# A decoder layer on eight cores: k packed ahead of q, the first gate step inside the last attention steps, and loads and copies at other times

## The chip, the cores and the metric

The kernel runs one inference step of a decoder layer on the 8 cores of one Trainium2 chip. Every core works on its own prompt chunk of 2048 tokens and its own 16 samples of 8 tokens, and the cores exchange nothing. The time is the device time in microseconds of the slowest core, the median over runs. TensorE (PE) multiplies matrices, VectorE (DVE), ScalarE (ACT) and GpSimd (POOL) work elementwise, and SyncE (SP) mostly issues transfers; GpSimd and ScalarE issue transfers as well.

## The reference

```python
h = x @ w_in + b_in            # split: A: q,k,v,z_a; B groups g=0..2: q,k,v; z_b; gates g_a, g_b
q, k = rope(q), rope(k)        # first quarter of each head of 64, both mixers
o_a = banded_attention(q_a, k_a, v_a, 127, sink)        # 16 q heads, 2 k/v heads
for g, (win, dil) in enumerate(((128, 1), (512, 4), (2048, 16))):
    o_g, lse_g = banded_attention(fold(q_g, dil), fold(k_g, dil), fold(v_g, dil), win // dil)
o_b = sum_g softmax_g(lse_g) * o_g                      # 8 q heads, 4 k/v heads
y_a, y_b = o_a * silu(z_a), o_b * silu(z_b)
m = sigmoid(g_a) * (y_a @ w_br_a) + sigmoid(g_b) * (y_b @ w_br_b)
y = LayerNorm(alpha * x + m @ w_out)
```

The samples do the same at position 16384, against caches of 128, 128, 512 and 2048 rows. Their outputs include the caches moved on by 8 rows, so each core also copies its caches from one place of DRAM to another.

## The kernel before

**Pieces.** The attention part is a list of 434 pieces. A piece is half of a projection: 8 matmuls of 512 columns (`L576`), or 16 of 256 for k and v of A or for a z (`L598`). The groups follow each other: B2 (dilation 16, pieces 0 to 99), B1 (100 to 175), B0 (176 to 279), A (280 to 433). A group is a list of tiles of 128 tokens; a halo tile gives k and v alone, a full tile q as well. `make_plan` writes the whole order down: it puts each other step at a piece number with a rank, and every engine walks the same list and takes its own part. So the order on each engine is fixed by these numbers, and TensorE does attention steps between the pieces.

**A tile's path.** TensorE projects into two PSUM banks in turn (`p_acc`). VectorE adds the bias (`L920`) into `kvf` (3 buffers) or `qf` (one). GpSimd's step `R` rotates k and q (`rope`, `L1200` to `L1204`) and casts them into `qkb`, one buffer for q and k, and v into `vt` (`L1179`, `L1182`, `L1185`). TensorE transposes k and then q, four blocks at a time (`T`, `L624`), VectorE copies k (`kT`), ScalarE q (`qT`). A unit is one score product (`QK`, `L633` for A), exp on ScalarE (`L834`), mask on VectorE (`L954`) and the product with v and with ones (`PV`, `L654`). A half tile of A has two units; then VectorE and ScalarE finish it: sum of denominators, ln, exp, product, product with z (`FIN`, `FINL`, `FINY`, `L1038` to `L1065`).

**Samples.** The cached rows come as units: a load of a block into `cbk` by GpSimd (`CL`), a product (`CQ`, `L670`), exp, mask and PV (`CP`). Several buffers of `cbk` are shared between the groups, so a load waits for the unit that used its place.

**Queues.** GpSimd issues, in its own program order between its casts, the x tiles (`xt`), all weights and the cache blocks; SyncE issues biases, stores of k and v, the x tiles of A (kept in DRAM as `xs`) and `xg`; ScalarE issues the copies of the caches (`bg_copy`, 80 large and 32 small): in the attention one large and one small for each four pieces from piece 298 on, the rest in the gates.

**Gates and output.** `pe_output` has 80 gate steps, 16 column blocks by 5 token groups of 512 or 384 tokens. A step is 16 + 16 matmuls for the two gates, 8 for y_a and 4 for y_b, with the block's weights in `wch` (two buffers). The first step's gate matmuls (`G0`, `L610`) stand in the attention's list in four parts; the rest of it follows the last PV. PSUM banks of even steps are the attention's `p_acc`, `p_tr` and `p_cu`, of odd steps its `p_st` (two), `p_ot` and `p_den`. The output product (`p_o`, `L747`) with its LayerNorm follows.

## Time and profile before

| | us |
|---|---|
| median of 3 runs (2015.87 to 2022.57) | 2017.37 |
| the profiled execution | 2012.15 |
| its span, slowest core (6) | 2010.6 |
| spans of the eight cores | 1990.0 to 2010.6 |
| TensorE busy | 1888.7 (94%) |
| VectorE, ScalarE, GpSimd busy | 829.1, 541.1, 553.5 |

A row of a timeline reads: start in us from the start of the span, duration, engine, line, operation and tiles, how many instructions stand together, and in brackets how long the engine had been idle before and what ended it. Matmuls in a timeline overlap by a little. The granted clock is a share of 2.4 GHz; 0.50 is 1.2 GHz. The cores 0, 2, 4 and 6 have spans of 2007.4 to 2010.6 us, the others of 1990.0 to 1992.9.

### The profile page before, as it was taken

What the parts mean: (1) busy time and instruction counts of PE and PEld (TensorE: products, weight loads), DVE (VectorE), ACT (ScalarE), POOL (GpSimd) and SP (SyncE); (2) the same over time, 40 slices, a digit from 0 to 9 for tenths busy, and PEclk for the clock granted to TensorE, in tenths of its full rate; (3) what the DMA queues carried; (4) which work ended last, traced back from release to release, by engine and by line L of the source; (5) the groups of instructions that cost most, each with busy time, mean ns of one, the idle gap of its engine ahead of it and who ended that gap; (6) DMA issues with size and microseconds to landing.
All of it is one profiled execution on the core that took longest, in us unless ns stands there. A gap on an engine that the chain in (4) does not pass through costs nothing.

```text
span 2010.6 us, 34407 instructions; the slowest of 8 cores (1990.0 to 2010.6 us)
## 1 busy us (share of the span) xinstructions
PE 1888.7 (94%) x12005; PEld 986.8 (49%) x12150; DVE 829.1 (41%) x1388; ACT 541.1 (27%) x816; POOL 553.5 (28%) x1176
## 2 busy tenths in 40 slices
PE   5899999999989979899997899999999999999997
PEld 1344444445555545555553455555555554544443
DVE  0344445554445425566664211111111111139877
ACT  0333332223434425455555211111111111100000
POOL 3455565554433432222231111111111111100000
PEclk9999999999999989999998899999999999999999
DMA  9868799779885757776527266557655653596632
GB/s 165 141 118 155 123 169 170 130 131 188 169 168 121 145 108 169 166 187 170 149 56 251 75 165 157 136 146 186 171 144 144 163 150 78 106 266 213 237 115 84
DMA packets 77574, 305.93 MB, mean 152 GB/s; under 512 B 17632, under 2 KB 36960, under 8 KB 66656
## 3 DMA queue, kind: packets, MB, share of 16 engines
q0 software_dynamic: 30384, 124.57, 37.9%
q10 hardware_dynamic: 3584, 89.27, 15.2%
q1 hardware_dynamic: 43440, 89.89, 13.8%
q8 instruction: 102, 1.67, 0.4%
q14 instruction: 64, 0.52, 0.1%
HBM read 383.82 MB, written 131.60 MB: 256 GB/s over the span
## 4 chain that ended last, share of the span: by engine, by line
PE 80%; DMA 9%; issue 3%; ACT 3%; POOL 2%; DVE 2%; ACTq 0%; DVEq 0%; POOLq 0%; SPq 0%
PE p_acc L576 23%; PE p_o L747 12%; PE p_ga L707 11%; PE p_gb L712 11%; PE p_ma L723 6%; PE p_acc L598 5%; DMA cbk<-ck_b 4%; PE p_mb L728 3%; PE p_ot L654 2%; PE p_tr L624 2%; DMA xT<-xt 2%; PE p_den L654 1%; DMA wch<-wch 1%; PE p_st L638 1%; ACT biasKV L775 1%
## 5 line engine op out<-in xcount | busy, mean ns | idle before, releaser
L576 PE MATMUL p_acc<-w,xT 128*128 128x512 bf16 (+1 forms) x2709 | 625.3, 376 | 41.5 <-DMA w<-w_b2kv 16.5
L576 PEld LDWEIGHTS p_acc<-w,xT 128*128 128x128 bf16 x2800 | 258.6, 99 | 310.4 <-issue 85.8
L1086 DVE TENSOR_TENSOR tA<-p_ma,sa 128x384 f32<-128x384 f32 (+1 forms) x80 | 48.9, 611 | 545.6 <-PE p_ma L723 545.6
L707 PE MATMUL p_ga<-xg,wch 128*128 128x384 bf16 (+1 forms) x1264 | 246.4, 348 | 3.0 <-DMA wch<-wch 3.0
L712 PE MATMUL p_gb<-xg,wch 128*128 128x384 bf16 (+1 forms) x1264 | 244.8, 347 | 0.0
L747 PE MATMUL p_o<-wo,mT 128*128 128x512 bf16 x1066 | 233.7, 379 | 2.2 <-DVE tB L1089 1.1
L834 ACT ACTIVATE PT<-p_st 128x1024 bf16<-128x1024 f32 x165 | 168.0, 1018 | 180.9 <-PE p_st L638 119.0
L598 PE MATMUL p_acc<-xT,w 128*128 128x256 bf16 x1536 | 183.1, 275 | 0.0
L1227 POOL TENSOR_TENSOR mo<-tA,tB 128x384 bf16<-128x384 f32 (+1 forms) x64 | 68.0, 1062 | 416.5 <-DVE tB L1089 416.5
L707 PEld LDWEIGHTS p_ga<-xg,wch 128*128 128x128 bf16 x1264 | 124.0, 98 | 112.7 <-issue 5.6
L954 DVE TENSOR_TENSOR PT<-PT,maskt 128x1024 bf16<-128x1024 bf16 x165 | 124.4, 754 | 128.1 <-ACT PT L834 126.5
L712 PEld LDWEIGHTS p_gb<-xg,wch 128*128 128x128 bf16 x1264 | 123.7, 98 | 108.2
L747 PEld LDWEIGHTS p_o<-wo,mT 128*128 128x128 bf16 x1088 | 106.4, 98 | 129.4 <-issue 1.2
L598 PEld LDWEIGHTS p_acc<-xT,w 128*128 128x128 bf16 x1536 | 146.5, 98 | 26.9 <-issue 9.1
L870 ACT ACTIVATE sa<-p_ga,bfm_sb 128x384 f32<-128x384 f32 (+1 forms) x80 | 49.8, 623 | 362.0 <-PE p_ga L707 362.0
L1200 POOL TENSOR_TENSOR rt<-kvf,cs_sb 128x64 f32<-128x64 f32 (+1 forms) x90 | 28.5, 317 | 426.4 <-PE p_tr L624 391.5
L920 DVE TENSOR_TENSOR kvf<-p_acc,biasKV 128x512 f32<-128x512 f32 (+1 forms) x90 | 57.2, 636 | 122.2 <-PE p_acc L576 114.5
L874 ACT ACTIVATE sbg<-p_gb,bfm_sb 128x384 f32<-128x384 f32 (+1 forms) x80 | 49.8, 623 | 183.0 <-PE p_gb L712 183.0
L816 ACT ACTIVATE qT<-p_tr 128x512 bf16<-128x512 f32 x85 | 51.3, 603 | 157.8 <-PE p_tr L624 157.7
L654 PE MATMUL p_ot<-PT,vt 128*64 128x256 bf16 (+1 forms) x528 | 79.6, 317 | 7.7 <-DVE PT L954 4.1
L920 DVE TENSOR_TENSOR qf<-p_acc,biasQ 128x512 f32<-128x512 f32 x85 | 58.7, 690 | 47.1 <-PE p_acc L576 36.4
L654 PE MATMUL p_den<-PT,ones 128*64 128x256 bf16 (+1 forms) x528 | 76.0, 303 | 0.0
(121 smaller groups left out, 1973.2 us busy)
## 6 DMA issues: line engine op xcount, KB each, us to landing
sst_b<-cache_b ACTq DMA_DIRECT2D x64, 1020.0 KB, 7.8
xT<-xt POOLq DMA_DIRECT2D x73, 512.0 KB, 9.0
wch<-wch POOLq DMA_DIRECT2D x16, 1408.0 KB, 15.1
hs<-xo SPq DMA_DIRECT2D x17, 1024.0 KB, 8.5
cbk<-ck_b POOLq DMA_DIRECT2D x16, 1024.0 KB, 13.9
y<-hs SPq DMA_DIRECT2D x16, 1024.0 KB, 6.8
sst_b<-cache_b ACTq DMA_DIRECT2D x16, 1008.0 KB, 7.3
xs<-xT SPq DMA_DIRECT2D x17, 512.0 KB, 11.7
```

The lines of the kernel that those rows point to most:

```text
L576: mm = e.matmul(p_acc[st["bank"]][:, 0:st["w"]], lhsT=xT[n % 4][:, k, :], rhs=wslot[st["slot"]][:, k, 0:st["w"]], start=(k == 0), stop=(k ...
L598: mm = e.matmul(p_acc[st["bank"]][:, j * 256:(j + 1) * 256], lhsT=wslot[st["slot"]][:, k, cw * 128:(cw + 1) * 128], rhs=xall[:, s0:s0 + 2, ...
L654: mm = e.matmul(ptile[64 * e2:64 * e2 + 64, cp * w:cp * w + w], lhsT=lhs, rhs=rhs, start=(st["b"] == 0 and cp == 0), stop=True, skip_group ...
L707: mm = e.matmul(pg[s][0][:, 0:nn], lhsT=w[:, k, :], rhs=x[:, :, k, :], start=(k == 0), stop=(k == 15))
L712: mm = e.matmul(pg[s][1][:, 0:nn], lhsT=w[:, 16 + k, :], rhs=x[:, :, k, :], start=(k == 0), stop=(k == 15))
L723: mm = e.matmul(pg[s][2][:, 0:nn], lhsT=w[:, 32 + k, :], rhs=y, start=(k == 0), stop=(k == 7))
L728: mm = e.matmul(pg[s][3][:, 0:nn], lhsT=w[:, 40 + k, :], rhs=yb[:, k, n0:n0 + nn], start=(k == 0), stop=(k == 3))
L747: mm = e.matmul(po[b][:], lhsT=mT[n % 2][:, k, tl * 128:(tl + 1) * 128], rhs=wo[cg][:, k, :], start=(k == 0), stop=(k == 15))
L834: e.activation(out=PT[st["u"] % 2][:], in_=p_st[:], func=AF.Exp, scale=SCALE).then_inc(exped, 1)
L920: e.tensor_tensor(out=dst, in0=p_acc[st["bank"]][:, 0:st["w"]], in1=bias, op=ALU.add).then_inc(acc_free[st["bank"]], 1)
L954: e.tensor_tensor(out=pt, in0=pt, in1=m, op=ALU.mult).then_inc(masked, 1)
L1227: e.tensor_tensor(out=mo[r % 3][:, 0:nn] if n else mT[0][:, c, :], in0=tA[s][:, 0:nn], in1=tB[s][:, 0:nn], op=ALU.add).then_inc(m_rdy, 1)
```

## The change

1. GpSimd rotates k without waiting for the transposes of the tile before, then casts k, which has a count of its own (`packed_k`), then v; rotation and cast of q follow. The transpose of k waits for `packed_k`, that of q for `packed`.
2. The cos/sin table comes in two parts, that of the first nine tiles ahead of the bias, the rest after the third part of the q weights. The masks are issued without a wait, and `qbd` is zeroed by VectorE.
3. The second half of the z weights of A (`za1`) is issued 6 pieces later, and the cache units of B0 start 2 pieces later; units of A get other places in `cbk` and a longer lead.
4. The copies of the caches start at piece 330 instead of 298 (20 large and 20 small ones in the attention instead of 28 and 28), and in the gates one is issued at each step of the blocks 1 to 14, not at four of five.
5. `wch0` lies on tiles that are free after B0, and is loaded at piece 400, not after the last store of k and v.
6. The whole first gate step, in seven parts, stands among the last attention steps; transposes and units of the last two tiles stand earlier. The second gate step waits for the last exp ahead of its first matmul and for the last read of `p_ot` and `p_den` ahead of its third product; the wait for the last y is the fourth step's.
7. In the output, sixteen semaphores become two.

```diff
@@ make_plan: last tile, first gate step @@
+        if t is tiles[-1]:
+            i -= 2
...
+        if t in tiles[-2:]:
+            i = t["tr_at"][1] + 2
...
-            cur = i + 4
+            cur = i + (3 if t is tiles[-1] or t is tiles[-2] and hf else 4)
...
@@ make_plan: cache units, z weights @@
-    spread(a0 + 10, a0 + 62, [("B0", s) for s in range(0, NSAMP, 2)])
+    spread(a0 + 12, a0 + 62, [("B0", s) for s in range(0, NSAMP, 2)])
...
+        if nm == "A":
+            return (s % 4, 2 + s % 4 / 2, 2 + s % 4 / 2 + 0.5)
...
-            lead = 12 if nm == "B2" else 9
+            lead = {"B2": 12, "B1": 9, "B0": 11, "A": 16}[nm]
...
-          ("za1", 1, G["A"], G["B0"]["p_end"] + 2, G["B0"]["tiles"][-1]["p"][-1])]
+          ("za1", 1, G["A"], G["B0"]["p_end"] + 8, G["B0"]["tiles"][-1]["p"][-1])]
...
-    for h in range(4):
-        put(len(pieces) + 1 + h, -1, op="G0", h=h, t=tiles[-1])
+    for h in range(7):
+        put(len(pieces) + h, 2.7, op="G0", h=h, t=tiles[-1])
+    put(a0 + 120, 8, op="WG", t=tiles[-1])
...
@@ SBUF: places of wch (wch0_at: zTB, zTsB, sampNB, sampDB and the first 4096 bytes of cbk) @@
-        wch = [sb("wch0", [128, 44, 128], BF16, R6 + 17408), sb("wch1", [128, 44, 128], BF16, R7)]
+        wch = [sb("wch0", [128, 44, 128], BF16, wch0_at), sb("wch1", [128, 44, 128], BF16, hs_at)]
...
@@ pe_attention @@
                 elif op == "G0":
...
+                    elif h == 4:
+                        e.wait_ge(tr_free, plan["count"]["tr"])
+                        e.wait_ge(y_done, G["A"]["tiles"][2 + 9]["units"][0]["y"])
+                    elif h == 5:
+                        e.wait_ge(ya1_in[0], 16)
+                    elif h == 6:
+                        e.wait_ge(c_fin, C_A)
...
                     if st["j0"] is None:
-                        e.wait_ge(packed, n + 1)
+                        e.wait_ge(packed_k, n + 1)
                         src = [g["nq"] + 128 * c for c in range(g["nch"])]
                     else:
+                        e.wait_ge(packed, n + 1)
                         src = [128 * (st["j0"] + j) for j in range(4)]
...
@@ pe_output @@
-                if it == 0:
-                    e.wait_ge(tr_free, plan["count"]["tr"])
-                    e.wait_ge(c_fin, C_A)
+                if it == 1:
+                    e.wait_ge(exped, plan["count"]["u"])
+                else:
+                    e.wait_ge(sa_rdy, it - 1)
...
                 if it == 1:
                     e.wait_ge(fin_dve, units[-1]["fd"])
+                if it == 3:
                     e.wait_ge(y_done, n_y)
...
@@ act_attention, act_output: copies @@
-                    if a0 + 18 <= piece < a1 - 24:
+                    if a0 + 50 <= piece < a1 - 24:
...
-                if n < 4 and 1 <= c < 15 and big:
+                if 1 <= c < 15 and big:
...
-                    e.wait_ge(y_done, n_y)
+                    e.wait_ge(cq_done, C_A)
...
@@ dve_program @@
+            e.memset(qbd[:], 0.0).then_inc(qbd_zero, 1)
...
@@ pool_attention @@
+                elif op == "WG":
+                    e.wait_ge(y_done, b0_sfin["y"])
+                    e.dma_start(out=wch[0][:], in_=wch_d[0].rearrange("p (k n) -> p k n", k=44)).then_inc(wch_in[0], 16)
...
+                    e.wait_ge(acc_free[t["p"][0]["bank"]], t["p"][0]["use"] + 1)
+                    if n == CS0:
+                        e.wait_ge(cs_in, 32)
+                    rope(e, t, kv[:, 0:nk], 0, nhk)
                     if n:
                         e.wait_ge(tr_full, tr_last[n - 1] + 1)
...
+                    e.wait_ge(roped, t["k_roped"])
+                    e.tensor_copy(out=qkb[:, nq:nq + nk], in_=kv[:, 0:nk]).then_inc(packed_k, 1)
+                    if t["kv_before"] is not None:
+                        e.wait_ge(pv_done, t["kv_before"] + 1)
+                    op_ = e.tensor_copy(out=vt[:, t["kv"], 0:nk], in_=kv[:, nk:2 * nk])
                     if t["full"]:
...
-                        e.tensor_copy(out=qkb[:, 0:nq], in_=qf[:, 0:nq])
...
+                        op_ = e.tensor_copy(out=qkb[:, 0:nq], in_=qf[:, 0:nq])
+                    op_.then_inc(packed, 1)
...
@@ pool_program @@
-            e.wait_ge(mask_in, 16)
-            e.dma_start(out=maskt[:, 0:M_ID], in_=masks_d[:, 0:M_ID]).then_inc(mask_in, 16)
-            e.memset(qbd[:], 0.0).then_inc(qbd_zero, 1)
+            e.dma_start(out=maskt[:, 0:M_ID], in_=masks_d[:, 0:M_ID]).then_inc(mask2_in, 16)
...
-            e.dma_start(out=wch[0][:], in_=wch_d[0].rearrange("p (k n) -> p k n", k=44)).then_inc(wch_in[0], 16)
...
@@ sp_program @@
+            e.dma_start(out=cs_sb[:, 0:CS0], in_=cs_d[:, 0:CS0]).then_inc(cs_in, 16)
             sp_bias(e, G["B2"])
-            e.wait_ge(w_in[0][2], 16)
-            e.dma_start(out=cs_sb[:], in_=cs_d).then_inc(cs_in, 16)
...
+            e.wait_ge(cs_in, 16)
+            e.wait_ge(w_in[1][2], 16)
+            e.dma_start(out=cs_sb[:, CS0:], in_=cs_d[:, CS0:]).then_inc(cs_in, 16)
```

What the tables of numbers do to the order shows at three places.

On GpSimd, a full tile of B2, before (`kvf` k and v, `qf` q in f32, `qkb` both in bf16):

```order
L1200 TENSOR_TENSOR rt_83<-kvf_81,cs_sb 128x64 [waits tr_full,acc_free1]
L1201 TENSOR_TENSOR rt_84<-kvf_81,cs_sb 128x64
L1203 TENSOR_TENSOR kvf_81<-rt_83,rt_84 128x4x8 [waits roped]
L1204 TENSOR_TENSOR kvf_81<-rt_83,rt_84 128x4x8
L1200 TENSOR_TENSOR rt_83<-qf,cs_sb 128x128 [waits acc_free0]
L1201 TENSOR_TENSOR rt_84<-qf,cs_sb 128x128
L1203 TENSOR_TENSOR qf<-rt_83,rt_84 128x8x8 [waits roped]
L1204 TENSOR_TENSOR qf<-rt_83,rt_84 128x8x8
L1179 CAST qkb<-qf 128x512 [waits roped]
L1182 CAST qkb<-kvf_81 128x256
L1185 CAST vt<-kvf_81 128x256
```

and now:

```order
L1237 TENSOR_TENSOR rt_83<-kvf_81,cs_sb 128x64 [waits acc_free1]
L1238 TENSOR_TENSOR rt_84<-kvf_81,cs_sb 128x64
L1240 TENSOR_TENSOR kvf_81<-rt_83,rt_84 128x4x8 [waits roped]
L1241 TENSOR_TENSOR kvf_81<-rt_83,rt_84 128x4x8
L1212 CAST qkb<-kvf_81 128x256 [waits tr_full,roped]
L1215 CAST vt<-kvf_81 128x256
L1237 TENSOR_TENSOR rt_83<-qf,cs_sb 128x128 [waits acc_free0]
L1238 TENSOR_TENSOR rt_84<-qf,cs_sb 128x128
L1240 TENSOR_TENSOR qf<-rt_83,rt_84 128x8x8 [waits roped]
L1241 TENSOR_TENSOR qf<-rt_83,rt_84 128x8x8
L1221 CAST qkb<-qf 128x512 [waits roped]
```

k's rotation has lost its wait for `tr_full`, k's and v's casts stand ahead of q's rotation, and `packed` is counted by q's cast, not by v's.

On GpSimd at the end of B0, before (`w_za` z weights of A, `ck_b` cache blocks of B0):

```order
L1137 DMA w_54<-w_za 128x2048 [waits acc_full1]
L1137 DMA w_54<-w_za 128x2048
L1137 DMA w_55<-w_za 128x2048 [waits acc_full1]
L1137 DMA w_54<-w_za 128x2048
L1137 DMA w_55<-w_za 128x2048
L1137 DMA w_54<-w_za 128x2048
L1137 DMA w_55<-w_za 128x2048
...
L1137 DMA w_55<-w_za 128x2048
L1164 DMA cbk<-ck_b 128x512 [waits cp_done] x2
```

and now:

```order
L1169 DMA w_54<-w_za 128x2048 [waits acc_full1]
L1169 DMA w_54<-w_za 128x2048 x3
...
L1199 DMA cbk<-ck_b 128x512 [waits cp_done] x2
L1169 DMA w_55<-w_za 128x2048 [waits acc_full1]
L1169 DMA w_55<-w_za 128x2048
...
L1169 DMA w_55<-w_za 128x2048 x2
L1199 DMA cbk<-ck_b 128x512 [waits cp_done] x2
```

The first two cache blocks stood behind eight parts of weights and now stand behind four; the second two stand behind all eight.

On TensorE at the end of the attention, before (`p_ga` and `p_gb` the gates of the first step, `p_ma` its y_a product):

```order
L610 MATMUL p_ga<-xg_59,wch_106 128x512 [waits wch_in0,xg_in0,acc_free0,acc_free1]
L610 MATMUL p_ga<-xg_59,wch_106 128x512 x7
L633 MATMUL p_st<-qT_92,kT 128x512 [waits tr_free,exped]
L633 MATMUL p_st<-qT_92,kT 128x512
L624 MATMUL p_tr<-maskt,qkb 128x128 [waits tr_free]
L624 MATMUL p_tr<-maskt,qkb 128x128 x3
L610 MATMUL p_ga<-xg_59,wch_106 128x512 x8
...
L654 MATMUL p_ot<-PT_88,vt 64x512 [waits masked]
L654 MATMUL p_den<-PT_88,ones 64x512
...
L723 MATMUL p_ma<-accD,wch_106 128x512 [waits wch_in0,tr_free,c_fin,y_done,ya1_in0]
L723 MATMUL p_ma<-accD,wch_106 128x512 x3
```

now, at the same place:

```order
L667 MATMUL p_st<-qT_93,kT 128x512 [waits tr_free,exped]
L667 MATMUL p_st<-qT_93,kT 128x512
L633 MATMUL p_ga<-xg_59,wch_109 128x512 [waits wch_in0,xg_in0,acc_free0]
L633 MATMUL p_ga<-xg_59,wch_109 128x512 x15
L688 MATMUL p_ot<-PT_88,vt 64x512 [waits masked]
L688 MATMUL p_den<-PT_88,ones 64x512
L688 MATMUL p_ot<-PT_88,vt 64x512
L688 MATMUL p_den<-PT_88,ones 64x512
L667 MATMUL p_st<-qT_93,kT 128x512 [waits tr_free,exped]
L667 MATMUL p_st<-qT_93,kT 128x512
L633 MATMUL p_gb<-xg_59,wch_109 128x512 [waits acc_free1]
L633 MATMUL p_gb<-xg_59,wch_109 128x512 x7
```

and behind the last score product:

```order
L644 MATMUL p_mb<-accN,wch_109 128x512 [waits c_fin]
L644 MATMUL p_mb<-accN,wch_109 128x512 x3
L688 MATMUL p_ot<-PT_88,vt 64x512 [waits masked]
L688 MATMUL p_den<-PT_88,ones 64x512
L688 MATMUL p_ot<-PT_88,vt 64x512
L688 MATMUL p_den<-PT_88,ones 64x512
L738 MATMUL p_ga<-xg_60,wch_109 128x384 [waits xg_in1,exped]
L738 MATMUL p_ga<-xg_60,wch_109 128x384 x15
L743 MATMUL p_gb<-xg_60,wch_109 128x384 x16
```

The gate parts have moved behind one more score product and are longer; y_a and y_b products of the first step stand ahead of the last PV, and the second step (`xg_60`) follows it at once.

## Rows read from the trace of the kernel before

**Rows 1.** Windows: length, busy PE PEld DVE ACT POOL (x), PEclk, DMA share, GB/s.
```profile
0.00:60.00 60.00, 33.20 (x105) 12.01 (x108) 5.50 (x10) 1.59 (x3) 22.82 (x54) 0.91 0.99 165
...
700.00:745.00 45.00, 33.01 (x209) 17.95 (x210) 11.84 (x25) 8.26 (x14) 11.37 (x26) 0.81 0.60 120
...
1080.00:1121.00 41.00, 21.24 (x88) 6.87 (x86) 16.14 (x26) 15.83 (x22) 0.53 (x1) 0.67 0.65 201
1121.00:1640.00 519.00, 517.68 (x2805) 276.77 (x2829) 78.54 (x129) 79.60 (x128) 78.27 (x78) 1.00 0.58 150
```

**Rows 2.** What TensorE waited for, whole span: total us, times, longest.
```profile
PE p_tr L624 <- POOL vt L1185: 16.6, 19, 4.5
...
PE p_ga L610 <- DMA wch<-wch: 8.3, 1, 8.3
```

**Rows 3.** TensorE in order of time, 0 to 75 us: start, duration, what.
```profile
25.38 8.11 PE L576 MATMUL p_acc<-w,xT 128*128 128x512 bf16 x24 [1.46 <-DMA xT<-xt]
37.96 0.37 PE L624 MATMUL p_tr<-maskt,qkb 128*128 128x128 bf16 x2 [4.47 <-POOL vt L1185]
...
52.97 7.97 PE L576 MATMUL p_acc<-w,xT 128*128 128x512 bf16 x23 [4.28 <-DMA xT<-xt]
```

**Rows 4.** GpSimd in order of time, 0 to 80 us.
```profile
35.74 0.31 POOL L1200 TENSOR_TENSOR rt<-kvf,cs_sb 128x64 f32<-128x64 f32 x1 [6.57 <-DMA cs_sb<-cs]
...
37.76 0.60 POOL L1140 DMA_DIRECT2D xT<-xt  x1
```

**Rows 5.** GpSimd, one full tile of the first group.
```profile
63.22 0.31 POOL L1200 TENSOR_TENSOR rt<-kvf,cs_sb 128x64 f32<-128x64 f32 x1 [9.34 <-PE p_tr L624]
...
67.47 0.40 POOL L1185 CAST vt<-kvf 128x256 bf16<-128x256 f32 x1
```

**Rows 6.** The chain that ended last: start, duration, what.
```profile
1775.05 10.74 PE p_o L747 x49
```

**Rows 7.** GpSimd in order of time, 690 to 765 us.
```profile
697.78 1.07 POOL L1164 DMA_DIRECT2D cbk<-ck_b  x2
```

**Rows 8.** TensorE in order of time, 690 to 765 us.
```profile
692.49 1.91 PE L576 MATMUL p_acc<-w,xT 128*128 128x256 bf16 x16 [0.99 <-DVE zTB L940]
...
707.26 3.36 PE L576 MATMUL p_acc<-w,xT 128*128 128x256 bf16 x16 [3.03 <-DMA xT<-xs]
...
722.70 0.21 PE L670 MATMUL p_cu<-qbd,cbk 128*128 128x32 bf16 x2 [4.45 <-DMA cbk<-ck_b]
...
723.84 5.35 PE L576 MATMUL p_acc<-w,xT 128*128 128x256 bf16 x23
...
735.17 0.27 PE L624 MATMUL p_tr<-maskt,qkb 128*128 128x128 bf16 x1 [3.87 <-POOL vt L1185]
```

**Rows 9.** TensorE in order of time, 830 to 850 us.
```profile
841.04 0.21 PE L670 MATMUL p_cu<-qbd,cbk 128*128 128x32 bf16 x2 [4.71 <-DMA cbk<-ck_b]
...
841.54 3.62 PE L598 MATMUL p_acc<-xT,w 128*128 128x256 bf16 x16
```

**Rows 10.** GpSimd in order of time, 805 to 815 us.
```profile
812.31 1.05 POOL L1164 DMA_DIRECT2D cbk<-ck_b  x2 [6.79 <-PE p_cu L685]
```

**Rows 11.** TensorE in order of time, 1020 to 1125 us.
```profile
1079.15 0.39 PE L633 MATMUL p_st<-qT,kT 64*128 64x512 bf16 x2
...
1101.67 0.41 PE L654 MATMUL p_ot<-PT,vt 128*64 128x512 bf16 x2 [1.41 <-DVE nsum L1039]
...
1110.80 0.64 PE L654 MATMUL p_ot<-PT,vt 128*64 128x512 bf16 x2 [2.07 <-DVE PT L954]
...
1116.67 1.49 PE L723 MATMUL p_ma<-accD,wch 128*128 128x512 bf16 x3 [4.81 <-DVE ytile L1065]
...
1120.63 2.76 PE L707 MATMUL p_ga<-xg,wch 128*128 128x384 bf16 x16
```

**Rows 12.** The page, transfers issued: KB each, us from issue to landing.
```profile
wch<-wch POOLq DMA_DIRECT2D x16, 1408.0 KB, 15.1
```

**Rows 13.** ScalarE in order of time, 1060 to 1125 us.
```profile
1082.46 0.59 ACT L816 ACTIVATE qT<-p_tr 128x512 bf16<-128x512 f32 x1
```

More of the change, by code:

```diff
@@ L36 @@
 XT0 = {"f16": 0, "f4": 33, "nat": 54}
-NXT = 72
+NXT, CS0 = 72, 9
 NKV = 6
@@ L520, in build_program @@
         samp_tile = plan["samp"]
+        b0_sfin = next(st for st in steps if st["op"] == "SFIN" and st["t"] is samp_tile["B0"])
         bg_big = [("B2", s, 8 + 510 * k, 510) for s in range(NSAMP) for k in range(4)] + [("B1", s, 8, 504) for s in range(NSAMP)]
@@ L602, in pe_attention @@
                 elif op == "G0":
-                    which, half = divmod(st["h"], 2)
-                    if st["h"] == 0:
+                    h, n0, nn = st["h"], *gate_groups[0]
+                    if h == 0:
                         e.wait_ge(wch_in[0], 16)
@@ L607, in pe_attention @@
                         e.wait_ge(acc_free[0], plan["use"][0])
+                    elif h == 2:
                         e.wait_ge(acc_free[1], plan["use"][1])
[L609 to L612 removed]
+                    elif h == 4:
[5 more added lines that the diff above has]
+                        e.wait_ge(c_fin, C_A)
+                    if h < 4:
+                        which, half = divmod(h, 2)
+                        for k in range(8 * half, 8 * half + 8):
+                            mm = e.matmul(pg[0][which][:], lhsT=wch[0][:, 16 * which + k, :], rhs=xg[0][:, :, k, :], start=(k == 0), stop=(k == 15))
+                        if half:
+                            mm.then_inc(g_full[which][0], 1)
+                    elif h < 6:
+                        for k in range(4 * (h - 4), 4 * (h - 4) + 4):
+                            y = ya0[:, k, n0:n0 + nn] if k < 4 else ya1[:, k - 4, n0:n0 + nn]
+                            mm = e.matmul(pg[0][2][:, 0:nn], lhsT=wch[0][:, 32 + k, :], rhs=y, start=(k == 0), stop=(k == 7))
+                        if h == 5:
+                            mm.then_inc(g_full[2][0], 1)
+                    else:
+                        for k in range(4):
+                            mm = e.matmul(pg[0][3][:, 0:nn], lhsT=wch[0][:, 40 + k, :], rhs=yb[:, k, n0:n0 + nn], start=(k == 0), stop=(k == 3))
+                        mm.then_inc(g_full[3][0], 1)
                 elif op == "T":
@@ L756, in out_order @@
                 for cg, tl in order:
-                    yield dict(n=n, cg=cg, tl=tl, tile=t0 + tl, b=no % 8, u=no // 8, last=(cg == 3))
+                    yield dict(n=n, cg=cg, tl=tl, tile=t0 + tl, no=no, b=no % 8, u=no // 8, last=(cg == 3))
                     no += 1
```

77 lines of the change are left out of this document (33 added, 44 removed).

## The prediction, made before the changed kernel ran

> **What bounds the kernel now.** I read the windows by stage first, then what TensorE waits for, then the timelines around its long waits. In the gate stage (1121 to 1640 us) TensorE is busy 517.68 of 519 us at granted clock 1.00, so nothing is to be won there [rows 1]. The losses lie ahead of it. Between 700 and 745 us it is busy 33.01 of 45 us at a mean clock of 0.81, and between 1080 and 1121 us 21.24 of 41 us at 0.67 [rows 1]. In the list of waits stand 16.6 us for the rows that GpSimd packs (19 waits) and 8.3 us for the first gate weights [rows 2]. What counts is therefore when a buffer or a transfer arrives, not how busy the other engines are. I price each part on the slowest core of the profiled execution and add up.
>
> **Prologue: cos and sin in two parts, masks and zeroing moved.** The first transpose stood 4.47 us behind the packing, which itself had stood 6.57 us behind the cos/sin table; a little later a tile of x came 4.28 us late [rows 3, 4]. The part for nine tiles is an eighth of the table and is now issued first; `qbd` is zeroed on VectorE, which waits for its first sums then. So TensorE can pass the transpose where the 8.11 us block ends, at 33.5 us instead of 37.96 [rows 3]. But what it needs next is the x tile at 52.97. GpSimd issues that load at 37.76 [rows 4]. It will issue it some 10 us sooner, yet the load stands in one queue behind the q weights and the masks, and the transfer engines are busy 0.99 of the time in this stretch [rows 1]. The wait moves from the transpose to the x tile. The gain lies between 0 (the tile lands as before) and 4.5 us (the whole transpose wait); I take 1, since what ends last here is a transfer in a full queue.
>
> The Trainium skill ("DMA: Bandwidth & Descriptors", Issuing engines are not separate DMA queues) says that transfers issued by different engines run on the same 16 transfer engines and interleave. By that rule the larger part of the table, though SyncE issues it, still takes its share from the x tile, and this term would be near 0 and the sum 52. The busy share of 0.99 agrees with it.
>
> **Rows of k packed first.** A full tile of the first group takes GpSimd from 63.22 to 67.87 us: rotation of k and of q, then the casts of q, k and v, and all of it starts only when the last transpose of the tile before is through [rows 5]. Every transpose waited for the last cast. Now k's rotation needs no such wait, k's cast comes next, and the transpose of k waits for it alone. That of q stands at least one piece later (8 matmuls of 10.74/49 = 0.219 us, 1.75 us [rows 6]), and q's packing ends no later than before, for it is the same work in another order, with k's rotation ahead of the wait. Of the 16.6 us, 4.47 are the prologue's and 3.87 those at 735 us, priced below; 17 waits with 8.3 us are left, half a microsecond each. I take 7.5. Bounds: 8.3, and 5 if every third tile meets such a half microsecond at q's transposes instead. The v cast now stands ahead of q's rotation and waits for an old PV; with six k/v buffers that PV is several tiles old, so I price it at 0. Were it late, q's packing and so the next tile would wait behind it.
>
> **z weights and first cache units later (700 to 745 us).** Before, eight parts of z weights go into GpSimd's queue in a row, then two cache blocks at 697.78 us [rows 7]; TensorE waits 4.45 us for them until 722.70, and 3.03 us for an x tile until 707.26 [rows 8]. Each wait is followed by the low clock level: 16 matmuls take 3.36 instead of 1.91 us, 23 take 5.35 instead of 2.75 (23/16 of 1.91) [rows 8]. Counted so over all matmuls until 742 us the slow clock costs 1.45 us after the first wait and 5.5 after the second. At 735.17 a transpose waits 3.87 us for the packing, which had waited for the transposes just ahead. After the change the cache blocks stand behind four parts of weights and are wanted two pieces later, and the x tile shares the engines with half of the weights. All of it together is 3.03 + 1.45 + 4.45 + 0.42 (the second block) + 5.5 + 3.87 = 18.7 us. I leave 1 us for the x tile and 0.3 for k's cast: 17.4. Bounds: 18.7, and 8 if only the packing wait and some 4 us of the rest go. New behind this: the later half of the z weights, wanted at piece 298, near 728 us. Issued near 705, it has over 20 us; the two cache blocks behind twice the weights needed 25 [rows 7, 8].
>
> **Copies of the caches start 32 pieces later.** 28 large copies stood in the attention, now 20; the gates take 60 instead of 52. At 841.04 us TensorE waits 4.71 us for a cache block issued at 812.31, and runs the next 16 matmuls in 3.62 instead of 1.91 us [rows 9, 10]. That load is issued at piece 326, and the copies now begin at piece 330, so it runs nearly alone. The stall with its slow clock is 4.71 + 1.7 + 0.8 (the PV and the 16 matmuls behind) = 7.2 us. The units of A get a longer lead on paper, but the first cannot go ahead of piece 338 and is wanted at 346, one piece less than before. I take 6; bounds 0 (the stall moves to that unit) and 7.2. The cache stalls between 570 and 690 us keep their orders and stay.
>
> **The first gate step among the last attention steps.** From the end of the last projection at 1079.15 to the second gate step at 1120.63 lie 41.5 us [rows 11]. In them: 8.3 us for the gate weights [rows 2], PVs that follow each other every 3.04 us (1101.67 to 1110.80, three of them) with little in between, and 4.81 us for the last finish [rows 11]. Now `wch0` has a place of its own and is loaded some 34 pieces ahead; such loads land in 15.1 us [rows 12]. One attention unit more stands ahead of the last projection, the 44 matmuls of the gate step (9.6 us at 0.219) fill the gaps between the rest, and the second step starts on banks that wait for the last exp only. Behind 1079.15 are left 5 score products and one transpose (2.0), 6 PVs (0.56 each, 3.4) and 9.6, together 15.0. On top come 2.6 us until ScalarE's copy, which ended at 1083.05, lets the next tile's score product start [rows 13]; 1 us for the last PV; and 2 us that the unit moved ahead costs, for ScalarE then has a sigmoid of four steps, an exp and a copy for every 4.9 us of TensorE. That gives 20.6: the second step starts at 1099.8 and the gain is 21. Bounds: 26.5 (only the work), and 17.6, if all six PVs keep 3.04 us each and the same 5.6 us come on top. The wait for the last `ytile` falls on the fourth step, 21 us of matmuls later, which I take as cover; gone, it would cost the rest of that chain, some 4.8 us as now.
>
> **The sum.** 1 + 7.5 + 17.4 + 6 + 21 = 53 us. The profiled execution took 2012.15 us with a span of 2010.6, so one like it would take 1959. The median of the runs before lies 5.2 us above it, and I carry that over: 1964. The output stage keeps its instructions with fewer semaphores: 0.
>
> **Rivals.**
> 1. The waits of 700 to 850 us move rather than go. For it: one queue on GpSimd, and 8 pieces of lead for the first unit of A under the copies, where nine were 4.71 us short before. Against: half of the weights leave the queue, and the copies start behind the load that stalled. The two terms then give 9 instead of 23.4: 1978.
> 2. The tail is bound by the chain of exp, mask, PV and finish. For it: 3.04 us a PV [rows 11]. Against: in VectorE's new order the next mask stands ahead of the finish's second half. With PVs at 3.04 us and half of the gate step's 9.6 us again for a low clock the gain is 13 instead of 21: 1972.
> 3. Slower: the gate stage becomes bound by transfers, with five large copies a column block instead of four. A block has 5 steps of 44 matmuls, 220; by 2805 in 519 us that is 40.7 us, its weights land in 15.1 [rows 12], and the transfer engines are busy 0.58 at 150 GB/s [rows 1]. A copy of 1.04 MB adds 26 GB/s, some 0.10. It decides only when a load takes over 40.7 us; at 45.7 each of 12 blocks loses 5 us, which cancels all the rest: 2024. No row brings it near.
> 4. More than forecast: x lands sooner (4.5) and the tail is pure work (26.5): 1955.
>
> **Chances and range.** Forecast 60%, rival 1 13%, rival 2 15%, rival 4 8%; 4% for rival 3 or a cover that I misread. What a measurement of this kernel can tell from no change is about 0.3% (6 us). Faster 0.95, same 0.02, slower 0.03. The likeliest case has 1956 to 1972; the range reaches up to take in rivals 1 and 2: 1950 to 1983.
>
> **What would show it.** In the windows, 1080 to 1100 us busy near 0.8 at clock 1.00, and 700 to 745 above 0.93. The packing: its 17 small waits gone and none above 1 us behind q's packing. The prologue: no wait at the first transpose, and one of about 9 us for the x tile. Wrong would be a wait for z weights, for cache blocks near piece 346, for `ya` in the first gate step, or for `wch` in the gates.

## The result: 1 per cent faster, less than half of the gain forecast

Runs that a disturbance of the chip made longer are left out of every comparison here. The kernel after took 1996.6 us (median of 4 runs, 1992.9 to 1999.8), the kernel before, on the same chip, 2017.4 (median of 3). The ratio of the means is 0.989, 95% interval 0.986 to 0.992: 21 to 22 us gained where 53 were forecast. 1996.6 lies outside the range of 1950 to 1983. The sign was right, the size was not.

To see where the time went I read, on all eight cores of one profiled execution of each kernel, when VectorE adds the bias to the k/v rows of certain tiles (counted from the start) and when it forms certain gate products. A step between two such marks, mean of eight cores, in us:

| step | before | after | change | forecast |
|---|---|---|---|---|
| start to 7th tile | 74.5 | 77.1 | +2.6 | -1 |
| 7th to 61st tile | 444.8 | 437.2 | -7.6 | -7.5 |
| 61st to 73rd tile | 170.9 | 171.1 | +0.2 | 0 |
| 73rd to 79th tile (some 700 to 790 us) | 120.6 | 104.7 | -15.9 | -17.4 |
| 79th to 85th tile (790 to 920) | 132.2 | 130.1 | -2.1 | -6 |
| 85th to 90th tile | 98.5 | 97.7 | -0.8 | 0 |
| 90th tile to 2nd gate step | 75.3 | 58.2 | -17.1 | -21 |
| 2nd to 6th gate step | 33.5 | 33.1 | -0.4 | 0 |
| 6th to 80th gate step | 602.1 | 627.5 | **+25.4** | 0 |

Ahead of the 6th gate step the change gains 41.2 us, and the gates give 25.4 back. The rows of the table add up to a gain of 16 us; between the slowest cores it is 19.3 (2010.6 to 1991.3), since the cores of even number were the slower ones before and gained more. TensorE's waits on the slowest core of the profiled execution after (core 4; total us, times, longest) name what for:

```profile
PE p_ga L738 <- DMA wch<-wch: 21.3, 3, 11.8
PE p_acc L589 <- DMA w<-w_b2kv: 18.4, 4, 12.5
PE p_acc L589 <- DMA xT<-xt: 9.8, 3, 5.9
PE p_cu L704 <- DMA cbk<-ck_b: 6.0, 2, 3.1
...
PE p_acc L589 <- DMA w<-w_b2q: 4.9, 3, 2.0
```

The 16.6 us for the packing [rows 2] are gone from this list altogether. In place of 8.3 us for the first gate weights [rows 2], and one wait of 3.0 us for later ones, stand three waits for later ones. Every core has such waits, 15.0 to 27.4 us in 3 to 6 of them. The windows of the same core (columns as in [rows 1]):

```profile
700.00:745.00 45.00, 43.19 (x410) 29.51 (x411) 18.99 (x47) 20.67 (x40) 17.22 (x35) 1.00 0.54 105
...
1080.00:1100.00 20.00, 19.95 (x110) 10.61 (x110) 4.90 (x9) 4.86 (x9) 3.84 (x4) 1.00 0.54 121
...
1120.00:1640.00 520.00, 501.21 (x2686) 265.97 (x2708) 75.05 (x124) 76.50 (x123) 73.22 (x73) 0.98 0.92 168
```

700 to 745 us is busy at 0.96 and clock 1.00 (before 0.73 and 0.81, [rows 1]). But the gates, where the transfer engines' share was 0.58 at 150 GB/s, now have 0.92 at 168, and TensorE stands 19 us. In TensorE's timeline of the gates the two longest waits are

```profile
1314.87 6.24 PE L738 MATMUL p_ga<-xg,wch 128*128 128x512 bf16 x16 [5.59 <-DMA wch<-wch]
...
1451.08 6.40 PE L738 MATMUL p_ga<-xg,wch 128*128 128x512 bf16 x16 [11.85 <-DMA wch<-wch]
```

Behind each, 16 matmuls that take 3.62 us elsewhere take 6.24 and 6.40, at the lower clock (granted 0.50 and 0.52): a wait of 5.6 us costs 8.2. On GpSimd, which issues the load of the next gate weights, the timeline ahead of the longer one reads

```profile
1419.60 1.00 POOL L1264 TENSOR_TENSOR mo<-tA,tB 128x384 bf16<-128x384 f32 x1 [25.87 <-DMA m_s<-mo]
1420.54 0.57 POOL L1250 DMA_DIRECT2D wch<-wch  x1
```

This load was due 40.44 us after the one at 1359.98 (the distance of two such loads in the kernel before), at 1400.4, and went out 20 us late: GpSimd stood behind the store of a gate product, since there are only three `mo` buffers. The waits of GpSimd for such stores, which the kernel before does not have:

```profile
POOL mo L1264 <- DMA m_s<-mo: 75.4, 5, 25.9
```

So two things come together. Weights issued in time land late (30.3 us, before 15.1 [rows 12]), and some are issued late. The late landing comes first: on core 4 the loads issued from 1108.85 us on, a block apart, land after 20.9, 30.1, 37.8, 38.3 and 39.1 us. A load issued in time has 38.6 us before TensorE wants it. On core 0 one that was issued in time, at 1218.06, is the first to miss that:

```profile
wch<-wch POOLq DMA_DIRECT2D x1, 1408.0 KB, 39.8
...
1258.13 3.61 PE L738 MATMUL p_ga<-xg,wch 128*128 128x512 bf16 x16 [1.50 <-DMA wch<-wch]
```

That wait is short. At the long ones, from 5 us up, the load was also issued late. Both have one root, the traffic. For 1220 to 1506 us (seven blocks, 286 us) the view of transfers gives, first for the kernel before (core 6): queue, packets, MB, share; then what was issued, KB each and median us to landing

```profile
q10 hardware_dynamic: 912, 29.25, 32.4%
q0 software_dynamic: 1008, 10.09, 21.1%
q1 hardware_dynamic: 4464, 5.18, 7.2%
...
sst_b<-cache_b ACTq DMA_DIRECT2D x28, 1020.0 KB, 7.6
wch<-wch POOLq DMA_DIRECT2D x7, 1408.0 KB, 15.1
hs<-xo SPq DMA_DIRECT2D x2, 1024.0 KB, 19.8
```

and for the kernel after (core 4)

```profile
q10 hardware_dynamic: 1040, 33.40, 55.0%
q0 software_dynamic: 961, 9.73, 28.0%
q1 hardware_dynamic: 4288, 5.06, 7.2%
...
sst_b<-cache_b ACTq DMA_DIRECT2D x29, 1020.0 KB, 16.0
...
wch<-wch POOLq DMA_DIRECT2D x7, 1408.0 KB, 30.3
hs<-xo SPq DMA_DIRECT2D x2, 1024.0 KB, 43.9
m_s<-mo SPq DMA_DIRECT2D x19, 96.0 KB, 20.6
```

q10 is ScalarE's queue with the copies, q0 GpSimd's with the weights. A seventh more bytes in q10 take 1.7 times the share: a copy's packets took 3.3 us of all 16 engines before (0.324 x 286 / 28) and 4.9 now (0.550 x 286 / 32). I read a share that grows faster than the bytes as transfer engines that wait for something behind them; no run takes this apart.

### The profile page after: what moved, and what is told of

Same layout as the page of the kernel before. It is cut to its first block, busy times and chain, and to the rows that moved or that the text cites. A ratio compares the mean times of both kernels' runs of the same rounds, so it can differ in the third digit from the quotient of the medians.

```text
span 1991.3 us, 34563 instructions; the slowest of 8 cores (1971.4 to 1991.3 us)
## 1 busy us (share of the span) xinstructions
PE 1886.9 (95%) x12005; PEld 984.3 (49%) x12150; DVE 825.3 (41%) x1389; ACT 540.3 (27%) x816; POOL 549.3 (28%) x1175
## 3 DMA queue, kind: packets, MB, share of 16 engines
q0 software_dynamic: 30384, 124.57, 40.2%
q10 hardware_dynamic: 3584, 89.27, 21.2%
q1 hardware_dynamic: 43584, 89.89, 14.1%
## 4 chain that ended last, share of the span: by engine, by line
PE 79%; DMA 11%; ACT 4%; issue 3%; DVE 2%; POOL 1%; ACTq 0%; DVEq 0%; POOLq 0%; SPq 0%
PE p_acc L589 26%; PE p_o L778 12%; PE p_ga L738 10%; PE p_gb L743 9%; PE p_acc L611 5%; PE p_ma L754 5%; DMA wch<-wch 4%; DMA m_s<-mo 4%; PE p_ot L688 2%; DMA xT<-xt 2%; PE p_mb L759 2%; PE p_tr L658 2%; PE p_den L688 2%; PE p_st L672 1%; ACT biasKV L806 1%
## 5 line engine op out<-in xcount | busy, mean ns | idle before, releaser
L738 PE MATMUL p_ga<-xg,wch 128*128 128x384 bf16 (+1 forms) x1264 | 252.9, 355 | 21.4 <-DMA wch<-wch 21.3
L985 DVE TENSOR_TENSOR PT<-PT,maskt 128x1024 bf16<-128x1024 bf16 x165 | 119.7, 726 | 111.8 <-ACT PT L865 110.4
L1212 POOL CAST qkb<-kvf 128x256 bf16<-128x256 f32 (+1 forms) x90 | 37.7, 419 | 214.3 <-PE p_tr L658 209.8
```

The lines of the kernel that those rows point to most:

```text
L738: mm = e.matmul(pg[s][0][:, 0:nn], lhsT=w[:, k, :], rhs=x[:, :, k, :], start=(k == 0), stop=(k == 15))
L985: e.tensor_tensor(out=pt, in0=pt, in1=m, op=ALU.mult).then_inc(masked, 1)
```

## The experiments

Theory A: the fifth large copy in each column block of the gates makes the transfers of a block fill its time, and that costs the 25 us. Rivals: another edit (the new places of `wch`, `mT` and `hs`), or the mere number of copies and the lack of a step without one.

**b5: the kernel before with this edit alone.**

```diff
-                if n < 4 and 1 <= c < 15 and big:
+                if 1 <= c < 15 and big:
```

> The kernel before with one condition changed: in the gates a large copy is issued at each step, five a column block instead of four (all 52 are then out after some 10 blocks). Theory A (the transfers of a block no longer fit): a large copy takes 7.4 to 7.8 us, five are 37 to 39, and the block's weights alone take 10.4, together 47 to 49 us against 40.7 us of matmuls; each of ten blocks should overrun by some of that, TensorE waits for wch 15 to 30 us in all, and the kernel is slower by 15 to 25 us than before (2032 to 2042). Theory B (the gates got slower by the new places of the weights or the new waits of the second step): nothing changes here, 2017.

Measured: 2039.8 us, ratio to before 1.010 (1.008 to 1.011). From the 6th to the 80th gate step 620.8 instead of 602.1 us; the slowest core's list of waits (core 3) has

```profile
PE p_ga L707 <- DMA wch<-wch: 23.5, 5, 9.5
```

and GpSimd waits 81.6 us for stores to `m_s`. The one line does it, in the old places of all buffers. It costs 18.7 us where the gates of the kernel after lose 25.4; with 52 copies instead of 60 it lasts 10 blocks instead of 12, some 2 us a block in both.

**s45 and s90: five copies of fewer rows.** The changed kernel; every copy in the gates moves 4/5, or 9/10, of its rows, and the rest of those rows is left out.

```diff
-                    bg_copy(e, big.pop(0))
+                    nm_, s_, r_, n_ = big.pop(0)
+                    bg_copy(e, (nm_, s_, r_, n_ * 4 // 5))     # s90: n_ * 9 // 10
```

> The changed kernel, five copies a block as in it, but each copy of the gate stage carries four fifths of its rows (the last fifth of the rows is not copied), so a block moves what four full copies do. If bytes decide: 5 x 6.2 + 10.4 = 41 us fits about in 40.7, the waits for wch are mostly gone, and the time is 1971 to 1978. If the missing pause after the fifth step decides (one copy on each step, none left out), it stays near 1996.

> The changed kernel with five copies per column block of 9/10 of the rows each; the last tenth of the rows copied in the gates is left out. With 4/5 the gates took 600.4 us, with all rows 627.5 (means of eight cores, from the 6th to the 80th gate step). Theory of a threshold (copies and gate weights must land within the 40.7 us of a block, and only what exceeds it stalls): the loss stays under half of 27 us, gates 604 to 612. Rival in proportion to the bytes above 4/5: 613 to 615. Rival that any fifth copy's last part collides with the weights: over 618.

Measured: s45 1966.9 us (ratio 0.975, 0.973 to 0.976), gates 600.4. s90 1967.4 us (0.974, 0.972 to 0.977), gates 600.5. So neither the number of copies nor the missing pause counts, the bytes do, and not in proportion: at 4/5 and 9/10 nothing is lost, at 10/10 27 us. For s45 I had expected 1971 to 1978 us, for s90 gates of 604 to 612; both lost less. In s90 the share is as high as in the kernel after, yet everything is in time (core 1, same stretch as above):

```profile
q10 hardware_dynamic: 1136, 33.77, 52.8%
q0 software_dynamic: 1008, 10.09, 29.4%
...
sst_b<-cache_b ACTq DMA_DIRECT2D x29, 918.0 KB, 12.4
wch<-wch POOLq DMA_DIRECT2D x7, 1408.0 KB, 27.5
```

The weights need 27.5 us, nearly as long as in the kernel after, and TensorE waits 2.5 us for weights in all, where the kernel before had 3.0: no load of this core takes over 32.8 of the 38.6 us that it may take. GpSimd waits only 8.5 us for stores, so it issues all loads but one in time. All queues of the stretch moved 44.8 MB before (157 GB/s) and 49.2 in s90 (172). All rows without a stall would be 33.77/0.9 = 37.5, and with the rest 52.9 MB or 185 GB/s. The eight cores of the kernel after moved 164 to 177 GB/s in this stretch, those of b5 168 to 176. Single stretches of 80 us had more, up to 189 and 196, so this is what the mix reaches over several blocks and not a bound for every moment. 185 is above it.

The same in traffic of HBM: a copy from HBM to HBM goes by it twice, and GpSimd's loads are read as f32, twice their size in SBUF. For the whole kernel before this rule gives 518 MB (2 x 89.27 + 2 x 124.57 + 89.89), and the profile's own account is 384 MB read and 132 written. For 1220 to 1506 us it gives (2 x 29.25 + 2 x 10.09 + 5.2)/286 = 293 GB/s before and 324 in s90. Core 4 of the kernel after had 319 while it stalled and core 3, the fastest there, 335; all rows without a stall would want 351.

The Trainium skill ("DMA: Bandwidth & Descriptors", Specifications) puts the limit of a core on HBM near 358 GB/s. The trace fits a limit of about that size and does not place it: 351 wanted over 286 us was too much although it is below 358, the busiest 80 us (core 1 of b5, 1380 to 1460) had 356, and loads alone ran above it for 17 us (377 GB/s, core 6 before, 1085 to 1102).

How much of a long wait is late issue and how much late landing was not tried on the chip: a kernel with six `mo` buffers, which would tell them apart, has not run. By the traces each is needed: at 1451 us on core 4 a load issued 20 us sooner with the same 30.3 us would have been in time, and so would one issued as late that landed in 15.1.

**g4, g4_a18 and g4_a34: copies at four of five steps again.** The changed kernel with

```diff
-                if 1 <= c < 15 and big:
+                if n < 4 and 1 <= c < 15 and big:
...
-                    if a0 + 50 <= piece < a1 - 24:
+                    if a0 + 18 <= piece < a1 - 24:     # g4_a18; g4_a34: a0 + 34; g4: as it was
```

> The changed kernel with that condition as before: four large copies a block (four large copies are then left for the output stage). Theory A: the waits for wch but that in block 15 go, from the second to the last gate step it takes 602 us as before instead of 627.5, and the time is 1996.6 - 25 = 1971 to 1973. Theory B: the gates keep their waits, 1996.

> The changed kernel with both edits of the copies undone: they start at piece 298 again, 28 large and 28 small in the attention, 52 in the gates, four a block. If the later start is what took the cache stall near 841 us away, it comes back on the cores of even number, with 5 to 7 us: 1976 to 1980. If not, as g4: 1971 to 1973.

> The changed kernel with four of five gate steps and the copies in the attention from a0 + 34 on, with no pause: 24 large and 24 small ones there, 56 large and 8 small left for 56 steps, so the 8 small ones stand ahead of the output loads. Theory A: the stall at the cache block near 841 us returns for most (5 to 7 us) and 8 small copies cost the output stage under 8 us: 1972 to 1980. Rival (any copy left over delays hs by its own landing and more, as 16 cost 22 us): 1980 to 1986.

Measured: g4 1991.8 us (0.987, 0.985 to 0.988), g4_a18 1979.8 (0.980, 0.978 to 0.982), g4_a34 1977.6 (0.979, 0.977 to 0.981). In g4 the gates take 601.8 us, as theory A says, but the time hardly falls, which I had not expected: 72 copies were left for 56 steps, and the 16 left over go out together at the start of the output stage, ahead of its loads. From the 80th gate step to the end it then takes 272.5 instead of 247.8 us. Waits of g4 (core 0):

```profile
PE p_o L778 <- DVE hs L1128: 20.1, 2, 19.1
```

With the earlier starts 0 and 8 small copies are left over, and this is gone. In g4_a34 waits for cache blocks come back (core 0: 13.5 us in 4, after 6.0 in 2), and the 79th to 85th tile takes 134.1 instead of 130.1 us (137 to 140 on four cores, 130.1 on the others). So the later start of the copies was worth about 4 us, and it had to be paid for somewhere.

**m3: the copies closer together in the attention.** g4, and in the attention a large and a small one every third piece instead of every fourth:

```diff
-                        if piece % 4 == 0 and big:
+                        if piece % 3 == 0 and big:
...
-                        if piece % 4 == 2 and small:
+                        if piece % 3 == 1 and small:
```

> The changed kernel with copies at four of the five gate steps of a column block, as before the change, and in the attention one large copy every third piece instead of every fourth (small ones likewise), still from piece a0 + 50. So some 27 large copies go in the attention and 58 of all sizes are left for 56 gate steps, where the run with only the four steps had 72 for 56 and 16 left over. Theory A (the bytes of a column block decide in the gates, and leftover copies cost the output stage): gates 601 to 604 us, no wait for hs in the output stage, and the whole time 1966 to 1972, like the run with copies cut to four fifths (1966.9). Rival (closer copies in the attention starve the cache blocks and x tiles between 800 and 1000 us): gates 602 us but 5 to 15 us more ahead of them, 1972 to 1985.

Measured: 2018.8 us, ratio 0.999 (0.997 to 1.000). The gates take 603.3 us and nothing is left over, but the stretch from the 79th to the 90th tile takes 267.5 instead of 227.8 us. The rival had this mechanism, but at most 15 us for it instead of 40. The same limit shows in the attention: from 860 to 1040 us core 4 of m3 moves 169 GB/s at a share of 0.93, where the kernel after moves 142 at 0.67, and seven copies more make all other transfers late. A window of core 4, and its transfers from 860 to 1040 us, after:

```profile
900.00:940.00 40.00, 38.18 (x289) 23.15 (x288) 24.18 (x54) 22.76 (x39) 11.39 (x24) 1.00 0.76 169
...
sst_b<-cache_b ACTq DMA_DIRECT2D x14, 1020.0 KB, 9.7
xT<-xs SPq DMA_DIRECT2D x6, 512.0 KB, 8.4
...
ya_s<-ytile SPq DMA_DIRECT2D x9, 128.0 KB, 6.5
```

and m3:

```profile
900.00:940.00 40.00, 16.72 (x113) 9.27 (x110) 8.81 (x20) 6.55 (x11) 4.77 (x12) 0.70 0.75 175
...
sst_b<-cache_b ACTq DMA_DIRECT2D x19, 1020.0 KB, 17.6
xT<-xs SPq DMA_DIRECT2D x6, 512.0 KB, 45.7
...
ya_s<-ytile SPq DMA_DIRECT2D x6, 128.0 KB, 31.6
```

The store of a `ytile` takes 31.6 instead of 6.5 us; VectorE stands up to 26.0 us for it ahead of the next finish, and TensorE, whose PV needs the mask that VectorE applies behind that, 23.3 us. TensorE's list for this kernel (core 4) begins with

```profile
PE p_ot L688 <- DVE PT L985: 40.7, 4, 23.3
```

It names VectorE, but what ended last is a store.

**hole: a version with room everywhere.** g4, the copies in the attention from a0 + 18 on every fourth piece, but none around the cache block that TensorE waited for before at 841 us [rows 9]:

```diff
-                    if a0 + 50 <= piece < a1 - 24:
+                    if a0 + 18 <= piece < a0 + 42 or a0 + 50 <= piece < a1 - 24:
```

> The changed kernel with copies at four of the five gate steps of a block, and in the attention from piece a0 + 18 on, one large copy every fourth piece as before the change, but none from a0 + 42 to a0 + 50, around the load of the cache block that stalled TensorE at 841 us before. 26 large and 26 small copies then go in the attention, 60 are left for 56 gate steps. Theory A (what decides in any stretch is how many copies of 7.4 us stand in how much time: 4 in 40.7 us beside gate weights, one in 7 us in the attention): no stall in the gates, 4 small copies (1 to 2 us each) ahead of the output loads, and 1967 to 1975. Rival (the copies from a0 + 18 on cost the attention what they save at the end, as with one every third piece): like the run with the start at a0 + 18, 1978 to 1983.

Measured: 1972.2 us, ratio 0.976 (0.974 to 0.978), in the range that theory A gave. Gates 601.7, the 79th to 85th tile 130.1 us as in the kernel after, no wait for `hs`. So it was not the late start of the copies that took the stall at 841 us away, but the free time around that one cache block. It computes all of the reference and beats both kernels: 0.976 of the time before, where the kernel after has 0.989, and the two intervals do not meet.

**The parts one by one.** Each puts one part of the change back, in m3 or in hole. The marks up to the 79th tile lie ahead of m3's stall, so they can be read there as well.

The packing, in m3 (the rotations and casts of `R` in the order of before, and `T` waits for all of it):

```diff
-                        e.wait_ge(packed_k, n + 1)
+                        e.wait_ge(packed, n + 1)
```

> The run m3 with the rows packed as before: rotation of k and q, then casts of q, k and v, and each transpose waits for the last. The prediction's term says 7.5 us slower than m3 (5 to 8.3), in the stretch between the seventh and the 61st tile, with some 17 small waits of the transposes for GpSimd back in the list. Rival: the gain seen there came from other edits, and this is within 2 us of m3.

The second half of the z weights, in m3:

```diff
-          ("za1", 1, G["A"], G["B0"]["p_end"] + 8, ...
+          ("za1", 1, G["A"], G["B0"]["p_end"] + 2, ...
```

> The run m3 with the second half of the z weights put back two pieces behind the first half, so that eight parts stand in a row ahead of the first cache blocks of B0 again. If this is the edit that removed the stalls between 700 and 745 us, the run is 12 to 18 us slower than m3, with waits for cbk or an x tile there. Rival: the two orders of the cache units alone did it, and this is within 3 us of m3.

The cache units of B0, in hole:

```diff
-    spread(a0 + 12, a0 + 62, [("B0", s) for s in range(0, NSAMP, 2)])
+    spread(a0 + 10, a0 + 62, [("B0", s) for s in range(0, NSAMP, 2)])
...
-            lead = {"B2": 12, "B1": 9, "B0": 11, "A": 16}[nm]
+            lead = {"B2": 12, "B1": 9, "B0": 9, "A": 16}[nm]
```

> The run hole with the cache units of B0 put back: first unit two pieces sooner (a0 + 10), blocks with a lead of 9 pieces. The landmarks between the 73rd and 79th tile (700 to 790 us) showed 3.5 us of 15.9 for the part of the z weights alone and 8.3 for the packing alone. If the rest is this edit, the stretch is 4 to 10 us longer than in hole and so is the kernel. Rival: the parts overlap, each hides behind the others, and this is under 2 us.

The load of the first gate weights, in hole:

```diff
-    put(a0 + 120, 8, op="WG", t=tiles[-1])
+    put(len(pieces) - 3, 8, op="WG", t=tiles[-1])
```

> The run hole with the first gate weights loaded three pieces before the end instead of some 34 pieces ahead. The prediction has 8.3 us of waiting and a low clock behind it for this load, which lands in 15 us or more: the first gate step then waits, and this is 8 to 14 us slower than hole, in the stretch from the last k/v bias add to the second gate step. Rival: the attention units between cover it, since the gate step can stand still while no other work is left only at the end: under 4 us.

The prologue, in m3 and in hole (one load of the table behind the first weights; masks and zeroing as before):

```diff
-            e.dma_start(out=cs_sb[:, 0:CS0], in_=cs_d[:, 0:CS0]).then_inc(cs_in, 16)
+            e.wait_ge(w_in[0][2], 16)
+            e.dma_start(out=cs_sb[:], in_=cs_d).then_inc(cs_in, 16)
```

> The run m3 with the prologue put back as before: cos and sin in one part behind the first weights, masks and the zeroing of qbd as before. By the landmarks of the profiled executions the new prologue costs 2.6 us up to the seventh tile (the larger part of the table and the q weights share the full queue), so this kernel would be 2 to 3 us faster than m3. The prediction's term says 1 us slower than m3. Rival: the 2.6 us are made up later, since later waits shrink by as much: no difference (within 1.5 us).

> The run hole with the prologue put back as before (cos and sin in one part, masks and zeroing as before). Theory (the larger part of the table takes its share from the q weights and x tiles in a full queue, 2.6 us up to the seventh tile by the landmarks): 2 to 3 us faster than hole, 1969 to 1970. Rival 1 (the prediction's term): 1 us slower, 1973. Rival 2 (later waits for a transfer shrink by what is lost sooner): within 1 us.

| put back | time (base) | ratio to before, interval | step of the marks against the base |
|---|---|---|---|
| packing | 2037.9 (2018.8) | 1.009, 1.006 to 1.012 | 13th to 61st tile +6.0, 73rd to 79th +8.3 |
| z weights | 2021.2 (2018.8) | 1.001, 0.999 to 1.003 | 73rd to 79th +3.5 |
| cache units | 1969.5 (1972.2) | 0.975, 0.973 to 0.977 | 73rd to 79th -0.1 |
| gate weights | 1972.7 (1972.2) | 0.977, 0.974 to 0.979 | 90th tile to 2nd gate step +1.8 |
| prologue | 2018.4 (2018.8) | 0.998, 0.996 to 1.000 | to the 7th tile -2.1 |
| prologue | 1973.1 (1972.2) | 0.977, 0.975 to 0.979 | to the 7th tile -1.7 |

What follows: the packing is the largest single part, 14 us of marks, more than the prediction's term for it, since the wait at 735 us [rows 8], counted among the z weights there, is its own. Its 19 us in the whole time are more than these two marks give; most of the rest lies from the 85th to the 90th tile (114.8 instead of 110.9 us), behind m3's stall, so I don't count it. The z weights alone are worth 3.5 us in this stretch, where I had expected 12 to 18, and the cache units of B0 nothing that can be seen, where I had expected 4 to 10. 8.3 + 3.5 is less than the 15.9 of the stretch. The other 4 us may need two parts at once or belong to an edit that was not put back; this stays open. The long lead of the first gate weights is worth 1.8 us at its mark and nothing in the time, where I had expected 8 to 14. The new prologue costs some 2 us at the seventh tile, and the time doesn't show it.

## Why the prediction was wrong, step by step

- **Prologue (1 us, measured -2.6 at its mark, some -2 when put back, 0 in the time).** The wait at the first transpose is gone, as said. But ahead of the x tile stand new ones (core 4):

```profile
41.09 1.02 PE L589 MATMUL p_acc<-w,xT 128*128 128x512 bf16 x4 [1.06 <-DMA w<-w_b2q]
...
44.24 1.86 PE L589 MATMUL p_acc<-w,xT 128*128 128x512 bf16 x4 [2.01 <-DMA w<-w_b2q]
...
47.90 1.86 PE L589 MATMUL p_acc<-w,xT 128*128 128x512 bf16 x4 [1.80 <-DMA w<-w_b2q]
55.63 7.83 PE L589 MATMUL p_acc<-w,xT 128*128 128x512 bf16 x23 [5.87 <-DMA xT<-xt]
```

  I had the x tile as next and 9 us for it. TensorE comes sooner to q weights that have not come sooner, and behind two of these three short waits 4 matmuls take 1.86 instead of 1.02 us, at the lower clock. In a stretch where the transfer engines are busy 0.99 nothing was gained by being early elsewhere.
- **Packing (7.5, measured 7.6 in its stretch, 6.6 when put back in m3).** Right, with no wait for GpSimd left at a transpose.
- **z weights and cache units (17.4, measured 15.9).** Right in size. In its parts it was not: putting the packing back costs 8.3 us of it, the z weights 3.5.
- **Copies later (6, measured 2.1, 4 by g4_a34).** The stall at 841 us was there on the even cores before (4.4, 2.6, 4.0 and 4.7 us) and on none of the odd ones. I read the slowest core, an even one, and the table above is a mean of eight. On that core, number 6, the step went from 136.5 to 130.1 us, as forecast; on the odd ones it grew by some 1 us.
- **Transition (21, measured 17.1).** The tail behind the last projection was right in its sum: 20.1 us (1055.80 to 1075.85) where 20.6 were worked out. Most of the missing 4 us lie ahead of it (core 4):

```profile
1049.75 0.38 PE L658 MATMUL p_tr<-maskt,qkb 128*128 128x128 bf16 x4 [2.15 <-DVE kT L977]
1049.97 3.04 PE L611 MATMUL p_acc<-xT,w 128*128 128x256 bf16 x16
...
1059.56 0.39 PE L667 MATMUL p_st<-qT,kT 64*128 64x512 bf16 x2 [2.49 <-ACT PT L865]
1059.90 5.30 PE L633 MATMUL p_ga<-xg,wch 128*128 128x512 bf16 x16
```

  The first wait, 2.15 us, is ahead of the tail, and 16 matmuls behind it take 3.04 instead of 1.91 us; the unit that was moved ahead stands there too. I had priced nothing ahead of 1079.15. The second wait, 2.49 us, and 5.30 instead of 3.62 us for the first 16 matmuls of the gates are inside the 20.1. And the 8.3 us for the gate weights did not need a lead of 34 pieces: in hole_wg the load goes out 17 us ahead of its step, and TensorE waits 0.9 us for it. Before, it went out 7 us ahead of where TensorE stopped.
- **Gates (0, measured -25.4): the step that failed.** Rival 3 was the right mechanism, and I gave it, with all else, 4%. Its price and its threshold were wrong. "A copy adds some 0.10" of busy share took the share as a measure of room, in proportion to bytes. It isn't: the share went from 0.58 to 0.92, and a copy's packets took 4.9 us of all engines instead of 3.3. And "decides only when a load takes over 40.7 us" took the length of a block for the time that a load has, which is 38.6 us, and looked at the one load alone. Ahead of it in GpSimd's order stands a buffer that waits for a store, in the kernel after for 20.6 us instead of 4.2, so the load is issued up to 20 us late, and then 30 us are enough to stall. Had I added what a block wants, a warning was at hand: 150 GB/s [rows 1] plus 26 is 176, and the one row of a full queue had 165 at a share of 0.99 [rows 1], though with no copies in it. Against that seemed to stand the 201 GB/s of the stretch from 1080 to 1121 [rows 1]; but its bytes were loads into SBUF, which reach over 400 GB/s there in single slices of the trace, and not copies that are read and written in HBM.

With the gates at no loss the time is near the forecast, but this is in part luck. s45 lies 52 us under before by the medians, forecast 53. Of these the marks up to the 80th gate step hold 42.3 us (mean of eight cores), the slowest core 46.7 (span 2010.6 to 1963.9, even cores having lost more before), and the rest is that the profiled execution before was 7 us shorter than the median on the chip of s45. So the terms were too large by 11 us for the mean core and by 6 for the slowest, and the difference of the executions made up for the latter.

## What to carry to other kernels

Work that is moved off one stage has to be paid in the stage that takes it: add up the transfers which that stage then wants in one period of its loop, in GB/s against the highest rate that this mix of transfers has reached anywhere in the trace, and not by the busy share. Here 172 GB/s cost nothing and 185 cost 25 us, with nothing run between, so the steepness of the step isn't shown. Watch for the landing time of successive loads, which grew block by block before TensorE waited at all, and for the small store whose buffer an engine waits for ahead of issuing the next large load. Follow a moved transfer to its very end: copies that no step takes any more stand in front of the next stage's loads (20 us in g4).

## What the runs showed of the hardware that I had not expected

- Landing times rose together for all queues before anything was lost: from 157 to 172 GB/s a gate weight load goes from 15.1 to 27.5 us and a copy from 7.6 to 12.4 (of 9/10 of the rows), with no loss to TensorE.
- Where copies inside HBM are most of the traffic, a core moved at most 177 GB/s over seven blocks. Loads that GpSimd issues, f32 in DRAM and bf16 in SBUF, are little faster: 190 GB/s at a share of 1.00, without a copy (before, 460 to 540 us). Loads that keep their type (`xg`, `ya`) move far more: the transfers of before between 1080 and 1121 us, a fortieth of the stretch in each number, read

```profile
GB/s 209 132 191 239 240 251 229 360 360 407 417 420 424 407 424 400 420 400 412 420 376 176 4 16 45 83 0 0 0 0 0 0 0 0 0 0 124 179 99 198
```

- The other queues' transfers suffered more than the copies: a 96 KB store went from 4.2 to 20.6 us, a 512 KB tile in m3 from 8.4 to 45.7, the large copies only by a factor of 2.
